# Splitting the eight silus of a LayerNorm tile into two batches of four

**Trace summary.** The page is one execution under the profiler, slowest core; times in us unless marked ns, Lnnn a source line. Parts: engine busy times, 40 slices in busy tenths (PEclk is TensorE's granted clock), DMA queues, the critical chain, the costliest instruction groups (busy, mean ns, idle before and its releaser), DMA issues.

```text
span 2523.6 us, 39519 instructions; the slowest of 8 cores (2512.3 to 2523.6 us)
## 1 busy us (share of the span) xinstructions
PE 2407.4 (95%) x12678; PEld 1147.7 (45%) x12678; DVE 1376.3 (55%) x2099; ACT 1049.3 (42%) x1647; POOL 700.6 (28%) x726
## 2 busy tenths in 40 slices
PE   6999999699999989898989999999999999999998
PEld 3544455344444545454534444444444444444443
DVE  4541111376643666666644444778777887832222
ACT  2212333255553565656552222555555555521111
POOL 4422444322202030303053332244443334300000
PEclk9999999899999999999989999999999999999999
DMA  8743663422213222222175654222332122254552
GB/s 203 195 122 92 142 144 99 117 63 67 65 41 59 35 59 37 57 36 57 43 161 149 171 163 126 59 68 67 84 81 62 51 61 65 73 187 159 192 190 102
DMA packets 180375, 252.82 MB, mean 100 GB/s; under 512 B 57040, under 2 KB 137040, under 8 KB 175952
## 3 DMA queue, kind: packets, MB, share of 16 engines
q1 hardware_dynamic: 161936, 208.35, 27.1%
q0 software_dynamic: 18240, 41.95, 10.7%
HBM read 196.79 MB, written 95.42 MB: 116 GB/s over the span
## 4 chain that ended last, share of the span: by engine, by line
PE 48%; issue 7%; ACT 6%; DVE 6%; POOL 2%; ACTq 0%; DVEq 0%; POOLq 0%
PE ps L37 43%; ACT cv L1502 3%; PE ps L960 3%; DVE cv L1510 2%; DVE ca L1510 2%; POOL ab L1426 2%; PE ps L943 1%; ACT ca L1490 1%; POOL at L872 1%; PE ps L127 1%; DVE c0v L1510 1%; PE ps L938 0%; ACT rl L1019 0%; ACT pT L1037 0%; DVE ca L1550 0%
## 5 line engine op out<-in xcount | busy, mean ns | idle before, releaser
L37 PE MATMUL ps<-t_uT,wuv 128*128 128x512 bf16 x1408 | 332.4, 379 | 3.1 <-DVE cv L1510 0.7
L37 PE MATMUL ps<-t_uT,wua 128*128 128x512 bf16 x1408 | 332.6, 379 | 0.7 <-DVE hT L1310 0.7
L1426 POOL TENSOR_TENSOR ab<-sa,cv 128x512 bf16<-128x512 f32 x154 | 195.9, 1272 | 370.6 <-DVE cv L1510 304.8
L37 PE MATMUL ps<-wd,actt 128*128 128x512 bf16 x1280 | 289.6, 382 | 3.3 <-DVE ca L1510 3.3
L1510 DVE SCALAR_TENSOR_TENSOR cv<-ps,t_vecs,cv 128x512 f32<-128x512 f32 (+1 forms) x352 | 218.2, 661 | 125.8 <-ACT cv L1502 125.8
L1510 DVE SCALAR_TENSOR_TENSOR ca<-ps,t_vecs,ca 128x512 f32<-128x512 f32 (+1 forms) x352 | 216.9, 657 | 0.3 <-ACT ca L1490 0.3
L37 PEld LDWEIGHTS ps<-t_uT,wuv 128*128 128x128 bf16 x1408 | 134.1, 97 | 180.6 <-issue 29.5
L37 PEld LDWEIGHTS ps<-t_uT,wua 128*128 128x128 bf16 x1408 | 137.6, 98 | 166.6 <-issue 0.9
L1465 ACT ACTIVATE sa<-ca 128x512 f32<-128x512 f32 x154 | 97.1, 631 | 267.2 <-DVE ca L1510 137.0
L37 PEld LDWEIGHTS ps<-wd,actt 128*128 128x128 bf16 x1280 | 125.8, 98 | 156.7 <-issue 7.6
L37 PE MATMUL ps<-t_wv,t_uT 128*128 128x512 bf16 x768 | 177.9, 388 | 18.0 <-DVE t_vt L629 12.7
(11 more groups left out here) (152 smaller groups left out, 3605.7 us busy)
## 6 DMA issues: line engine op xcount, KB each, us to landing
act_scr<-ab SPq DMA_DIRECT2D x20, 1024.0 KB, 4.3
t_xt<-x SPq DMA_DIRECT2D x32, 512.0 KB, 6.4
xt<-x SPq DMA_DIRECT2D x32, 512.0 KB, 4.8
h_scr<-hT SPq DMA_DIRECT2D x32, 512.0 KB, 5.4
ht<-h_scr SPq DMA_DIRECT2D x32, 512.0 KB, 3.6
out<-ot SPq DMA_DIRECT2D x32, 512.0 KB, 2.7
v_scr<-t_vt SPq DMA_DIRECT2D x96, 128.0 KB
vb<-v_scr SPq DMA_DIRECT2D x12, 1024.0 KB, 6.8
```

The costliest lines, as they stand in the source:

```text
L37: ins = e.matmul(out, lhsT=l, rhs=m, start=(i == 0), stop=(i == n - 1))
L1426: e.tensor_tensor(out=ab[b][:, tt * 512:(tt + 1) * 512], in0=sa[k % NSA][:], in1=buf(n, cv, c0v)[:], op=ALU.mult).then_inc(p_ab, 1)
```

**Starting point.**

| what | before |
|---|---|
| three executions, us | 2523.84, 2755.82, 2976.77 |
| the profiled execution's own time, us | 2525.16 |
| its span on the slowest core, us | 2523.6 |
| PE busy | 95% |
| DVE busy | 55% |
| ACT busy | 42% |
| POOL busy | 28% |
| mean granted TensorE clock, lowest to highest core | 0.983 to 0.987 |
| the stage of the change in the trace | about 512 to 765 us |

**Computes.**

```python
z = conv_a * sigmoid(conv_gate)
z = depthwise_conv(z, conv_dw_w, conv_dw_b)
z = silu(layer_norm(z, conv_ln_g, conv_ln_b))
conv_out = z @ w_conv_out
gates = sigmoid(gate_logits + b_gate)
merged = gates[0] * conv_out + gates[1] * attn_out
```

**Change tried.** ACT issues the next tile's silus in two places of a tile instead of one: channels 0 to 3 behind the sigmoid of block 2, channels 4 to 7 behind the sigmoid of block 5. Before, all eight stood behind the sigmoid of block 4. The first tile's silus, ahead of the loop, stay as they were.

```diff
-                def silu(tt):
+                def silu(tt, c0, c1):
                     if tt >= 2:
                         e.wait_ge(t_c, 8 * (tt - 1))
-                    for c in range(8):
+                    for c in range(c0, c1):
                         m = 8 * tt + c
                         e.wait_ge(v_tn, m + 1)
                         e.activation(out=sT[tt % 2][:, c, :], in_=tn[m % NTN][:], func=AF.Silu,
...
-                silu(0)
+                silu(0, 0, 8)
...
                         e.activation(out=ga[n % 2][:], in_=bank(GA_[n % 3]), func=AF.Sigmoid,
                                      bias=vcol(V_BGA + dc)).then_inc(a_ga, 1)
-                        if dc == 4 and tt + 1 < 8:
-                            silu(tt + 1)
+                        if dc in (2, 5) and tt + 1 < 8:
+                            silu(tt + 1, 4 * (dc // 5), 4 * (dc // 5) + 4)
```

**After the run.** New time over old: 1.0168, so slower.

| | before | after |
|---|---|---|
| median of the undisturbed executions, us | 2522.49 | 2563.43 |
| profiled execution's own time, us | 2525.16 | 2563.43 |
| its span on the slowest core, us | 2523.6 | 2561.9 |
| ratio of after to before, 95% interval | | 1.0168 [1.0125, 1.0211] |
| PE's waits for sigmoids in the stage, us (times) | 8.3 (8) | 35.9 (12) |

The changed kernel is 40.9 us slower by the medians; by the ratio it is 1.7% slower, with an interval of 1.3 to 2.1% that reaches over 2%. (The medians leave out executions in which the cores of a die ran disturbed, three of before at 2755.82 us and more and one of after at 2674.31 us.) The loss lies in the stage of the change: from the stage's first gate to the first projection behind it pass 255.7 us before (512.18 to 767.89) and 295.6 us after (509.75 to 805.30), 39.8 us more.

What follows compares the result with a forecast made beforehand. The prediction took PE to bound the stage, hardly ever standing still (8.3 us of waits for sigmoids). From 2523.84 us, six tiles at 4.0 us each added 24 us, giving 2548 us, range 2528 to 2562.

Steps and rivals of the forecast that it cites:

- this chain: In tiles making the next tile's silus: late-input first batch delays block 3's sigmoid, and PE's gate of block 6 starts 4.0 us later.
- That the pair of subtractions is slow because of the squares: On DVE, ahead of the first silus: the first pair takes 6.71 us while POOL squares for 7.01 us; otherwise inputs come over 5 us earlier.
- the sum of 6 x 4.0 = 24 us: Over the stage: six tiles with overlapping POOL squares each start gate 6 some 4.0 us later, +24 us in all.
- The 4.0 us of a tile: At gate 6: block ready at 629.77, then silu 0.72, table load 1.28, sigmoid 0.69; start about 632.6 instead of 628.63.
- That PE gives nothing back and that six tiles are hit: After gate 6, PE's ordered work and the LayerNorm chain behind its last conv_out recover none; squares overlap in six of seven tiles.
- That the second batch falls into slack: On ACT, later in the tile: the second four silus and the extra table loads fit ACT's slack; no time added.

**Why the prediction was right in direction and too small in size.**

The forecast was 2548 us, +24 us, with 2562 us as the upper end of its range; the kernel took 2563.43 us, 40.9 us more than before and just beyond that end. The forecast reasoned that the first batch of silus, with late inputs, holds ACT's sigmoid of block 3, that this sigmoid holds PE's gate of block 6, whose PSUM bank it must first have read, and that each of six tiles so loses 4.0 us. The direction and this chain were right; the price of a hold was too low.

**Main cause.** The first batch of silus stands ahead of the sigmoid of block 3, and its inputs are late because DVE's first pair of subtractions takes 6.8 to 7.7 us while POOL squares for 7.01 us. The held sigmoid makes PE wait 4.22 to 5.35 us for its bank in each of six tiles, 28.9 us in all against 1.35 us at the same gates before, and behind each wait TensorE's clock is granted at 0.50 for some 3 to 5 us, which loses 12.6 us more. With only the first batch moved the kernel took 2563.41 us, the whole loss; with only one eighth of the squares computed the split cost 2.6 us (2519.39 against 2516.84 us), and the stage of the change lasted 253.47 us with and without it.

**That the pair of subtractions is slow because of the squares** was read from their overlap, 6.71 beside 7.01 us, and was right. In all twelve tiles with squares of the two traces, before and after, the squares start first and the pair ends 1.14 to 1.16 us behind them. With one eighth of the squares it took 1.28 to 1.66 us. The Trainium skill, "SBUF — State Buffer", section "Who interferes with whom", says that a DVE instruction with two inputs in SBUF contends with a GpSimd instruction that reads SBUF; by that rule squares that run can hold the pair up, and the traces agree.

**The step that failed: the sum of 6 x 4.0 = 24 us** took the wait as its own price and put what PE does after it at nothing, without a reason. The rows of after show the clock at 1.00 before each wait and at 0.50 (1.2 GHz) behind it; a gate of eight matmuls takes 3.4 to 3.6 us there instead of 1.89, in the four tiles whose gate has all its matmuls in one row. Filling each wait with 16 useless matmuls kept the clock at 1.00 and brought 2549.23 us, 14.2 us less than without them, of which 1.8 us are shorter holds: this missing term is some 12.5 us. The Trainium skill, "TensorE: Matmul & The Clock Gate", section "HAM oscillation — how this bites in real kernels", describes a kernel whose waits throttle the clock again in every round of its loop; the trace here agrees, in six of six such tiles.

Within the stage the trace of before could not show that price, as PE's waits there were at most 1.17 us and its clock was 1.00 throughout. But right behind the stage the same trace holds a wait of 3.63 us, and windows show the clock around it (their length, PE's busy us, clock, DMA share, GB/s):

```profile
767.89 29.18 PE L37 MATMUL ps<-t_uT,t_wqk 128*128 128x512 bf16 x128 [3.63 <-PEq L741]
```

```profile
500.00:765.00 265.00, 254.56 (x1172) 1.00 0.18 58
765.00:768.00 3.00, 0.11 (x1) 0.89 0.25 87
768.00:770.00 2.00, 2.00 (x6) 0.50 0.00 0
770.00:772.00 2.00, 2.00 (x9) 0.82 0.00 0
772.00:776.00 4.00, 4.00 (x21) 1.00 0.00 2
```

That is 2 x 0.50 + 2 x 0.18 = 1.4 us lost behind one wait of 3.63 us. Added to each of the six it would have brought the sum to 24 + 8 = 32 us.

**The 4.0 us of a tile** were also somewhat small, by the choice of the tile. They were worked out from a pair of subtractions of 6.71 us, the shortest of the six in the trace of before (6.71 to 8.10, mean 7.30), because the squares had the longest lead on the pair there, 1.45 us of 0.06 to 1.45. In the changed kernel the six last 7.28 us on average, 0.57 us longer, which raises 4.0 to 4.6 us; six times that is 27.4 us, and the waits grew by 28.9 - 1.35 = 27.5 us. This is 3.5 us of the 16 that were missing; the clock's 12.6 us are the rest.

**That PE gives nothing back and that six tiles are hit** was right: in the seventh tile, which has no squares, PE does not wait at this gate, the wait of 1.16 to 1.17 us for a tile's first held gate stayed as it was, and the stage grew by 39.8 us, about as much as the waits and the clock together (40.1 us).

**That the second batch falls into slack** was right for this kernel: with the second batch put back behind the fifth sigmoid it took 2563.41 us, no difference. It is not a general truth: with the two batches behind the fifth and the sixth sigmoid, and none ahead of the sigmoid of block 3, the kernel took 2536.09 us, 13 us more than before, as the batch and its loads then delayed the tile's last sigmoids and the LayerNorm chain behind them.

**What to carry to other kernels.**

Where one engine's list feeds another engine's bank, work must not be moved ahead of the instruction that frees the bank unless the moved work's inputs are there by then; their time is read from the trace, over all tiles and not over the handiest. A wait given to a TensorE that was busy is priced with the granted clock behind it: here 28.9 us of waits brought 12.6 us more, while waits of 1.17 us brought none; a wait of like length elsewhere in the trace, with the clock behind it, gives a first price. If such a wait can't be avoided, matmuls without use that fill it can be a gain (14 us here).

**What had not been expected.**

Adding 96 matmuls whose results nothing reads made a kernel bound by PE faster by 14.2 us. And equal waits could go either way: in the kernel with the two batches behind the fifth and the sixth sigmoid, one wait of 3.06 us was followed by a gate of eight matmuls in 2.90 us, and another wait of 3.06 us by a gate in 1.89 us.
